# Values of attention group B computed as token rows, and the bias tables built in four rounds of two heads

## The chip, the cores and the metric

The kernel runs on one NeuronCore of one Trainium2 chip. The metric is the device time of one execution in microseconds. Before the change it is 2725.51 us, the median of three runs (2724.83 to 2726.12).

## The reference, cut to what matters

One layer of a streaming encoder over 2048 tokens of width 1024. The part in question is the first one: a normalised input times one combined weight matrix, plus a bias, split into queries, keys and values of two attention groups. Everything after it (two attentions, output projection, memory cross-attention, a gated feed-forward, a final norm) is left as it is.

```python
h = rmsnorm(x, g_mix[l])
proj = h @ w_in[l] + b_in[l]
qa = rotary(proj[..., :s1].reshape(b, s, A_Q_HEADS, HEAD_DIM), positions)
ka = rotary(proj[..., s1:s2].reshape(b, s, A_KV_HEADS, HEAD_DIM), positions)
va = proj[..., s2:s3].reshape(b, s, A_KV_HEADS, HEAD_DIM)
qb = proj[..., s3:s4].reshape(b, s, B_HEADS, HEAD_DIM)
kb = proj[..., s4:s5].reshape(b, s, B_HEADS, HEAD_DIM)
vb = proj[..., s5:].reshape(b, s, B_HEADS, HEAD_DIM)
# group B: its scores get a bias that depends on the clipped relative position
rel = jnp.clip(rel, -REL_CLIP, REL_CLIP) + REL_CLIP
bias = rel_bias.astype(jnp.float32)[:, rel]
```

Group B has 8 heads of 64 columns, so `vb` is 512 columns wide; `va` is 128 columns wide.

## The kernel before, in words

The program is a row of stages: products of the memory, the input projection (`stage_qkv`, lines 723 to 1140), attention, output projection, cross-attention, gate and up, down. Each number is split into a high and a low part, and a product is three matmuls (`split3`, lines 49 to 53: high by high, high by low, low by high).

`stage_qkv` works in 4 blocks of 512 tokens. In each block there are 18 items of 128 output columns: 8 that are not rotated (`unrot`, queries and keys of group B), 5 of values (`v`: one of group A, four of group B) and 5 that are rotated (`rot`). `Q_ORDER` (line 400) gives their order; below, "position" is the place in it, 0 to 17. An item is 8 times 3 matmuls, 24 in all, with the 128 weight columns stationary and 512 token columns moving, so its result has columns on the partitions and tokens along the row. There are 4 accumulator banks, used in turn (`acc[i % ACCS]`).

How the results leave the banks:
- `unrot`: ScalarE makes the high part (line 970), VectorE the low part (line 1063), SyncE stores both (line 830).
- `v`: ScalarE adds the bias (line 977); after the next item TensorE turns the result with four 128 by 128 transposes into a second bank (line 1136); VectorE copies that to SBUF (line 1086), and SyncE stores it as token rows (line 837).
- `rot`: VectorE adds the bias (line 1070) and multiplies by the cosine (line 1075); ScalarE's queue swaps the halves by four DMAs (line 986); VectorE multiplies by the sine and adds (lines 1039 and 1042); then high and low parts.

Each engine has its program written out in a loop over the items, and it works through it in that order. Before item i TensorE waits until the bank of item i - `ACCS` is free (`acc_free`, line 1106; for `rot` that is the end of line 1070) and until the item's weights are ready. Weights come three items ahead: a DMA on ScalarE's queue (line 420), the high part on ScalarE when an item is done (line 426), the low part on GpSimd (line 430). Beside this, the normed tokens of the next block are made in positions 6 to 13: VectorE scales a column tile (line 380), ScalarE takes its high part (line 385), VectorE its low part (line 389). VectorE also makes the angles of the rotation (lines 1004 to 1029, 1101).

The bias tables of group B are built in blocks 1 and 2, four heads each: a broadcast load (line 887), GpSimd's scaling (lines 921 and 923), a store and a skewed load back (lines 891 and 897), GpSimd's masks (lines 928 and 929), the store of the table (line 900). The stage's SyncE program ends with a wait for the last table (line 902), and the engines meet before attention starts.

Of the kernel before, what the change touches and what calls it, by code (L numbers as in the profile page):

```python
# [17 lines left out]
P = 128  # L18
# [7 lines left out]
HD = 64  # L26
# [368 lines left out]
Q_UNROT, Q_V, Q_ROT = 8, 5, 5  # L395
Q_ITEMS = Q_UNROT + Q_V + Q_ROT
# [3 lines left out]
Q_ORDER = (0, 4, 9, 1, 2, 3, 5, 8, 10, 11, 12, 13, 14, 15, 16, 17, 6, 7)  # L400
# [322 lines left out]
def stage_qkv(nc, x, x_t, ident, g_mix_t, first, h0, weights, b_in_t, positions, freq, rel_rev, ext_d, bias_d, qk_d, v_d,  # L723
# [6 lines left out]
    with ExitStack() as ctx:  # L730
# [12 lines left out]
        v_out = room.sb("v_out", [P, 2, 2, BT, HD])  # L743
# [7 lines left out]
        HB = 4  # L751
# [12 lines left out]
        s_vcopy = room.sem("s_v_copied")  # L764
        s_y = room.sem("s_y")
# [25 lines left out]
        def kind_of(m):  # L791
            return "unrot" if m < Q_UNROT else "v" if m < Q_UNROT + Q_V else "rot"
# [7 lines left out]
        outs = sorted((m for m in Q_ORDER if kind_of(m) != "v"),  # L800
# [21 lines left out]
        with nc.Block() as block:  # L822
            @block.sync
            def _(sp):
                def store(o):
                    sp.wait_ge(s_olo, o + 1)
                    b, j = o // N_OUT, outs[o % N_OUT]
                    j -= Q_V * (j >= Q_UNROT)
                    for part, buf in enumerate((o_hi, o_lo)):
                        sp.dma_start(qk_d[part, j, :, b * BANK:(b + 1) * BANK], raw(buf[:, o % OB, :])  # L830
                                     ).then_inc(s_st[o % OB], 16)

                def store_v(v):
                    b, m = v // Q_V, values[v % Q_V] - Q_UNROT
                    sp.wait_ge(s_vcopy, v + 1)
                    for x in range(2):
                        sp.dma_start(v_d[2 * m + x, :, b * BT:(b + 1) * BT, :], v_out[:, v % 2, x, :, :]
                                     ).then_inc(s_vst[v % 2], 16)

                def landed(o, v):  # L840


                    for j in range(OB):
                        sp.wait_ge(s_st[j], 32 * len(range(j, o, OB)))
                    for j in range(2):
                        sp.wait_ge(s_vst[j], 32 * len(range(j, v, 2)))

                sp.dma_start(bias[:, :], b_in_t).then_inc(s_const, 16)
                sp.dma_start(fr[:, :], freq).then_inc(s_const, 16)
                sp.dma_start(columns.gain[:, :], g_mix_t).then_inc(s_const, 16)  # L850
                for t in range(2):
                    columns.load_rows(sp, t, rows_of(x, BT + t))
                for n in range(XS):
                    columns.load(sp, n, x_t)
                for i in range(TOTAL + 3):
                    b, m = divmod(i, Q_ITEMS)
                    if i >= 3 and kind(i - 3) == "rot":
                        store(rot_out(rot(i - 3)))
                    if i >= 1 and kind(i - 1) == "unrot" and i - 1 < TOTAL:
                        store(unrot_out(i - 1))  # L860
                    if i >= 2 and i - 2 < TOTAL:
                        if kind(i - 2) == "v":
                            store_v(val(i - 2))
                    if i in (LAST + 4, LAST + 6):
                        z = (i - LAST - 4) // 2
                        if z == 0:
                            sp.wait_ge(weights.s_acc, LAST)
                            sp.wait_ge(s_tab, 16)
                            landed(N_OUT * (N_BLK - 1), Q_V * (N_BLK - 1))
# [12 lines left out]
                    if b in (1, 2):  # L882
                        g = b - 1
                        if m == 1:
                            if g == 1:
                                sp.wait_ge(s_tab, 16)
                            sp.dma_start(rel, rel_rev[g * HB:(g + 1) * HB, :].rearrange("(a h) r -> a h r", a=1)
                                         .to_broadcast([P, HB, N_REL])).then_inc(s_rel, 16)
                        if m == 7:
                            sp.wait_ge(s_ext, 2 * g + 2)  # L890
                            sp.dma_start(ext_d[g], ext[:, :, :].rearrange("p h n -> p (h n)")).then_inc(s_extd, 16)
                        if m == 11:
                            sp.wait_ge(s_extd, 16 * g + 16)
                            win = B_WIN * P
                            band_rows = bass.AP(ext_d.tensor, g * P * HB * EXT + P - 1,
                                                [[HB * EXT - 1, P], [EXT, HB], [1, win]])
                            sp.dma_start(band[:, :, :], band_rows).then_inc(s_band, 16)
                        if m == 16:
                            sp.wait_ge(s_mask, 2 * g + 2)
                            sp.dma_start(bias_d[g * HB:(g + 1) * HB].rearrange("h p n -> p h n"), band[:, :, :]  # L900
                                         ).then_inc(s_tab, 16)
                sp.wait_ge(s_tab, 32)

            @block.gpsimd
            def _(pool):
                columns.start_pool(pool)
                flat = (B_WIN * P - 1) - REL_CLIP
                for i in range(TOTAL):
# [6 lines left out]
                    if b in (1, 2):  # L915
                        g = b - 1
                        if m == 4:
                            pool.wait_ge(s_rel, 16 * g + 16)
                            if g == 1:
                                pool.wait_ge(s_extd, 16)  # L920
# [12 lines left out]
            def _(act):  # L933
                weights.load(act, Q_SLOTS)
                weights.load(act, Q_SLOTS + 1)
                act.wait_ge(s_const, 48)
# [15 lines left out]
                for i in range(TOTAL):  # L952
# [26 lines left out]
                    else:  # L979
# [14 lines left out]
            def _(dve):  # L994
                dve.wait_ge(s_const, 48)
# [55 lines left out]
                for i in range(TOTAL):  # L1051
# [29 lines left out]
                    if i >= 1 and kind(i - 1) == "v":  # L1081
                        v = val(i - 1)
                        if v >= 2:
                            dve.wait_ge(s_vst[v % 2], 32 * (v // 2))
                        dve.wait_ge(s_vt, v + 1)
                        dve.tensor_copy(v_out[:, v % 2, :, :, :].rearrange("p x t c -> p t x c"),
                                        v_turned[v % 2][:, :].rearrange("p (t x c) -> p t x c", t=BT, x=2)
                                        ).then_inc(s_vcopy, 1)
                    if n is not None:
# [9 lines left out]
                    if m == 10:  # L1099
                        dve.wait_ge(s_trig, 2 * b + 1)  # L1100
# [4 lines left out]
            def _(pe):  # L1105
                def acc_free(i):
# [3 lines left out]
                    elif kind(i) == "v":  # L1110
                        pe.wait_ge(s_vy, val(i) + 1)
                    else:
                        pe.wait_ge(s_y, rot(i) + 1)

                for i in range(TOTAL):
# [3 lines left out]
                    if i >= ACCS:  # L1119
                        acc_free(i - ACCS)  # L1120
                    pe.wait_ge(weights.s_lo, i + 1)
                    for k in range(KT):
# [3 lines left out]
                                      k == 0, k == KT - 1)  # L1126
                    last.then_inc(weights.s_acc, 1)
                    if m == SPREAD_AT and b + 1 < N_BLK:
                        columns.spread_factors(pe, ident[:, :], b)
                    if i >= 1 and kind(i - 1) == "v":  # L1130
                        v = val(i - 1)
                        pe.wait_ge(s_vy, v + 1)
                        if v >= 2:
                            pe.wait_ge(s_vcopy, v - 1)
                        for q in range(BT):
                            last = pe.transpose(v_turned[v % 2][:, q * P:(q + 1) * P],
# [59 lines left out]
def stage_attention(nc, qk_d, v_d, mix_d, bias_d, sinks8, weight, first, s_qk_stored, s_v_stored, ends):  # L1196
# [74 lines left out]
    with ExitStack() as ctx:  # L1271
# [64 lines left out]
        def stored(engine):  # L1336
# [4 lines left out]
            for j, semaphore in enumerate(s_v_stored):  # L1341
                engine.wait_ge(semaphore, 32 * len(range(j, N_BLK * Q_V, len(s_v_stored))))
# [1736 lines left out]
_INPUTS = ["x", "x_t", "g_mix_t", "x_t", "g_mix_t", "mem", "positions", "freq", "g_mix", "w_in", "b_in", "sinks", "rel_rev", "g_grp",  # L3079
# [4 lines left out]
def build(nc, a, out):  # L3084
# [4 lines left out]
    ext_d = scratch("ext_d", [2, P, 4 * EXT])  # L3089
# [9 lines left out]
    with ExitStack() as later:  # L3099
        later.callback(last_ends.close)  # L3100
        with ExitStack() as ctx, ExitStack() as until_mix:
# [5 lines left out]
            with ExitStack() as front:  # L3107
# [5 lines left out]
                stage_qkv(nc, a["x"], a["x_t"], ident, a["g_mix_t"], first, h0, weights, a["b_in"], a["positions"], a["freq"],  # L3113
# [36 lines left out]

# [38 lines left out]
```

## Time and profile before

| | us |
|---|---|
| median of three runs | 2725.51 |
| lowest, highest | 2724.83, 2726.12 |
| the profiled execution: its span, from the first to the last instruction | 2722.2 |
| busy in that span: TensorE matmuls | 2680.2 (98%) |
| VectorE | 1553.8 (57%) |
| ScalarE | 1042.0 (38%) |
| GpSimd | 1004.7 (37%) |

The span is what the profile has of its execution's own time; the median is 3.3 us longer, and that lies around the span. In the rows below, times are in us from the span's start. PE is TensorE's matmuls, PEld its weight loads, DVE is VectorE, ACT ScalarE, POOL GpSimd, SP SyncE; SPq and ACTq are DMAs issued by those queues. L1070 is line 1070 of the kernel. `out<-in` names the tiles an instruction writes and reads.

### The profile page before, as it was taken

What the parts mean: (1) busy time and instruction counts of PE and PEld (TensorE: products, weight loads), DVE (VectorE), ACT (ScalarE), POOL (GpSimd) and SP (SyncE); (2) the same over time, 40 slices, a digit from 0 to 9 for tenths busy, and PEclk for the clock granted to TensorE, in tenths of its full rate; (3) what the DMA queues carried; (4) which work ended last, traced back from release to release, by engine and by line L of the source; (5) the groups of instructions that cost most, each with busy time, mean ns of one, the idle gap of its engine ahead of it and who ended that gap; (6) DMA issues with size and microseconds to landing.
All of it is one profiled execution on the core that took longest, in us unless ns stands there. A gap on an engine that the chain in (4) does not pass through costs nothing.

```text
span 2722.2 us, 40351 instructions
## 1 busy us (share of the span) xinstructions
PE 2680.2 (98%) x14690; PEld 2235.1 (82%) x14690; DVE 1553.8 (57%) x2413; ACT 1042.0 (38%) x2069; POOL 1004.7 (37%) x778
## 2 busy tenths in 40 slices
PE   9999999999999999999999999999999999999998
PEld 9888888788888887888887888888888888788877
DVE  3266664677784332333337766668766666654365
ACT  6434333366784223333234333334333332222342
POOL 7745444311011113121125555455555543430031
PEclk9999999999999999999999999999999999999999
DMA  8868878544495342223235333335333326644454
GB/s 281 280 198 297 280 230 276 184 141 143 127 248 194 136 152 111 63 77 93 82 127 175 107 99 116 101 105 193 116 115 103 99 92 221 227 147 146 141 177 144
DMA packets 263722, 431.69 MB, mean 159 GB/s; under 512 B 18800, under 2 KB 158064, under 8 KB 262512
## 3 DMA queue, kind: packets, MB, share of 16 engines
q1 hardware_dynamic: 226112, 361.58, 40.7%
q10 hardware_dynamic: 37424, 67.65, 7.7%
q8 instruction: 114, 1.87, 0.3%
q14 instruction: 72, 0.59, 0.1%
HBM read 288.65 MB, written 135.27 MB: 156 GB/s over the span
## 4 chain that ended last, share of the span: by engine, by line
PE 56%; DVE 2%; DMA 1%; ACT 1%; SPq 1%; issue 1%; POOL 0%; POOLq 0%; ACTq 0%; DVEq 0%
PE gu_acc L51 10%; PE gu_acc L52 10%; PE gu_acc L53 10%; PE down_acc L51 4%; PE down_acc L53 4%; PE down_acc L52 4%; PE cross_sum_o L51 2%; PE cross_sum_s L51 2%; PE cross_sum_o L53 2%; PE cross_sum_s L53 2%; PE cross_sum_s L52 2%; PE cross_sum_o L52 2%; DMA beside_turned<-a_d 1%; DVE gu_t L2639 1%; PE cross_turned L2314 0%
## 5 line engine op out<-in xcount | busy, mean ns | idle before, releaser
L51 PE MATMUL gu_acc<-gu_t,shared_m 128*128 128x512 f32 x704 | 274.3, 390 | 3.2 <-DVE gu_t L2639 3.1
L53 PE MATMUL gu_acc<-gu_t,shared_m 128*128 128x512 f32 x704 | 273.9, 389 | 0.0
L52 PE MATMUL gu_acc<-gu_t,shared_m 128*128 128x512 f32 x704 | 273.9, 389 | 0.0
L430 POOL TENSOR_TENSOR front_wq_lo<-front_wq_raw,front_wq_hi 128x1024 fp32r<-128x1024 f32 x72 | 177.0, 2460 | 199.4 <-ACT front_wq_hi L426 199.2
L2582 ACT ACTIVATE shared_m<-kept_x 128x512 fp32r<-128x512 f32 x175 | 109.1, 628 | 213.6 <-PE gu_acc L53 179.7
L51 PEld LDWEIGHTS gu_acc<-gu_t,shared_m 128*128 128x128 f32 x704 | 132.1, 188 | 32.3 <-issue 3.7
L53 PEld LDWEIGHTS gu_acc<-gu_t,shared_m 128*128 128x128 f32 x704 | 132.1, 188 | 27.4
L52 PEld LDWEIGHTS gu_acc<-gu_t,shared_m 128*128 128x128 f32 x704 | 132.1, 188 | 27.3
L426 ACT ACTIVATE front_wq_hi<-front_wq_raw 128x1024 fp32r<-128x1024 f32 x72 | 76.1, 1057 | 187.1 <-PE qkv_acc L53 176.5
L51 PE MATMUL gu_acc<-shared_m 128*128 128x512 f32 x352 | 137.1, 390 | 0.4 <-DVE shared_m L1909 0.4
L53 PE MATMUL gu_acc<-shared_m 128*128 128x512 f32 x352 | 137.0, 389 | 0.0
L52 PE MATMUL gu_acc<-shared_m 128*128 128x512 f32 x352 | 136.9, 389 | 0.0
L2552 POOL TENSOR_TENSOR shared_m<-kept_x,shared_m 128x512 fp32r<-128x512 f32 x66 | 106.2, 1623 | 55.0 <-ACT shared_m L2582 41.9
L2552 POOL TENSOR_TENSOR shared_m<-ahead_w_even,shared_m 128x512 fp32r<-128x512 f32 x64 | 85.3, 1348 | 83.8 <-ACT shared_m L2582 83.8
L51 PE MATMUL qkv_acc<-head_h,front_wq_hi 128*128 128x512 f32 x288 | 113.3, 393 | 2.1 <-PEq L528 2.1
L51 PE MATMUL qkv_acc<-qkv_h,front_wq_hi 128*128 128x512 f32 x288 | 113.1, 393 | 0.0
L53 PE MATMUL qkv_acc<-head_h,front_wq_lo 128*128 128x512 f32 x288 | 112.2, 390 | 0.0
L53 PE MATMUL qkv_acc<-qkv_h,front_wq_lo 128*128 128x512 f32 x288 | 112.2, 390 | 0.0
L52 PE MATMUL qkv_acc<-head_h,front_wq_hi 128*128 128x512 f32 x288 | 112.0, 389 | 0.0
L52 PE MATMUL qkv_acc<-qkv_h,front_wq_hi 128*128 128x512 f32 x288 | 112.0, 389 | 0.0
L1333 DVE COPY att_turned_sb<-att_turned 128x512 f32<-128x512 f32 (+3 forms) x144 | 79.2, 577 | 48.6 <-PE att_turned L1614 48.4
L51 PE MATMUL cross_sum_o<-cross_n,beside_turned 128*128 128x512 f32 x256 | 101.4, 396 | 2.3 <-DVE beside_turned L2236 2.3
(353 smaller groups left out, 7458.1 us busy)
## 6 DMA issues: line engine op xcount, KB each, us to landing
front_wq_raw<-in_w_in ACTq DMA_DIRECT2D x69, 512.0 KB, 4.3
head_h<-qk_d SPq DMA_DIRECT2D x48, 512.0 KB, 5.4
ahead_w_even<-in_w_gate SPq DMA_DIRECT2D x44, 512.0 KB, 4.5
kept_x<-in_w_up SPq DMA_DIRECT2D x44, 512.0 KB, 4.4
a_d<-gu_a_mix SPq DMA_DIRECT2D x88, 256.0 KB, 3.2
a_d<-gu_a SPq DMA_DIRECT2D x66, 256.0 KB, 4.2
kept_x<-in_w_down SPq DMA_DIRECT2D x56, 256.0 KB, 4.7
shared_m<-a_d SPq DMA_DIRECT2D x19, 704.0 KB, 4.3
```

Of the source, the lines that this page charges most:

```text
L51: pe.matmul(out, l_hi, r_hi, start=first, stop=False)
L52: pe.matmul(out, l_hi, r_lo, start=False, stop=False)
L53: return pe.matmul(out, l_lo, r_hi, start=False, stop=last)
L426: act.activation(self.hi[:, i % Q_SLOTS, :], self.raw[:, i % Q_RAW, :], ACT.Copy).then_inc(self.s_hi, 1)
L430: pool.tensor_tensor(self.lo[:, i % Q_SLOTS, :], self.raw[:, i % Q_RAW, :], raw(self.hi[:, i % Q_SLOTS, :]), ALU.subtract).then_inc(self.s ...
L1333: instruction(turned_sb[:, s % 2, heads[0]:heads[-1] + 1, at:at + w], turned[j][:, 0:n].rearrange("p (h c) -> p h c", h=len(heads))).then_ ...
L2552: pool.tensor_tensor(w_lo[:, s % RS, :], w_source(s), raw(w_hi[:, s % RS, :]), ALU.subtract).then_inc(s_wlo_a, 1)
L2582: act.activation(w_hi[:, s % RS, :], w_source(s), ACT.Copy).then_inc(s_whi, 1)
L2639: dve.tensor_tensor(t_lo[q][:, cols], raw(t_lo[q][:, cols]), raw(t_hi[q][:, cols]), ALU.subtract).then_inc(s_tlo, 1)
```

## The change

Two edits.

First, the four value items of group B (9 to 12) become four "slabs". A slab holds the weights of all 512 value columns for two of the eight 128-row tiles of the contraction, in the same 128 by 1024 buffer. For each of the block's four groups of 128 tokens it issues 2 times 3 matmuls, with a 128 by 128 tile of the tokens stationary and 512 weight columns moving. The four token groups accumulate in four banks over the four slabs, and come out as token rows. VectorE adds the bias to each bank on the way out (`v_rows`), and two DMAs store all eight heads of a block. The bias row is loaded as a broadcast at the start of the stage, as its first DMA. The values of group A stay as they were, with their four transposes. The order of items is changed so that the four slabs stand at positions 7 to 10, behind the value item of group A at position 6 and ahead of the rotated ones. Accumulator banks go from 4 to 5, the banks for turned values from 2 to 1.

Second, the bias tables are built in all four blocks, two heads in each.

```diff
-Q_UNROT, Q_V, Q_ROT = 8, 5, 5
-Q_ITEMS = Q_UNROT + Q_V + Q_ROT
+Q_UNROT, Q_V, Q_SLABS, Q_ROT = 8, 1, 4, 5
+Q_ITEMS = Q_UNROT + Q_V + Q_SLABS + Q_ROT
+SLAB0 = Q_UNROT + Q_V
-Q_ORDER = (0, 4, 9, 1, 2, 3, 5, 8, 10, 11, 12, 13, 14, 15, 16, 17, 6, 7)
+Q_ORDER = (0, 4, 1, 2, 3, 5, 8, 9, 10, 11, 12, 13, 14, 15, 16, 17, 6, 7)
...
-        HB = 4
+        HB = 2
-        ACCS = 4
+        ACCS = 5
-        v_turned = [room.bank(f"v_turned{i}") for i in range(2)]
+        v_turned = room.bank("v_turned")
...
 SyncE:
+                def store_rows(b):
+                    sp.wait_ge(s_rows_out, BT * b + BT)
+                    for x in range(2):
+                        heads = slice(x * Q_SLABS, (x + 1) * Q_SLABS)
+                        sp.dma_start(v_d[2 + heads.start:2 + heads.stop, :, b * BT:(b + 1) * BT, :]
+                                     .rearrange("h p t c -> p h (t c)"),
+                                     v_rows[:, heads, :, :].rearrange("p h t c -> p h (t c)")).then_inc(s_vst[1], 16)
+                sp.dma_start(bias_v[:, :], b_v.to_broadcast([P, BANK])).then_inc(s_const, 16)
...
-                    if b in (1, 2):
-                        g = b - 1
+                    if b < 8 // HB:
+                        g = b
...
-                sp.wait_ge(s_tab, 32)
+                sp.wait_ge(s_tab, 16 * (8 // HB))
...
 VectorE, in iteration i, behind the rotated item's lines 1070 and 1075 and ahead of line 1090:
+                    if i >= 1 and item(i - 1) == SLAB0 + Q_SLABS - 1:
+                        if b >= 1:
+                            dve.wait_ge(s_vst[1], 32 * b)
+                        for t in range(BT):
+                            dve.wait_ge(s_rows, BT * b + t + 1)
+                            dve.tensor_tensor(v_rows[:, :, t, :],
+                                              acc[(i - Q_SLABS + t) % ACCS][:, :].rearrange("p (h c) -> p h c", c=HD),
+                                              bias_v[:, :].rearrange("p (h c) -> p h c", c=HD), ALU.add
+                                              ).then_inc(s_rows_out, 1)
...
 TensorE:
+                    elif kind(i) == "slab":
+                        pe.wait_ge(s_rows_out, BT * (i // Q_ITEMS) + item(i) - SLAB0 + 1)
...
+                def slab(i):
+                    b, j = i // Q_ITEMS, item(i) - SLAB0
+                    h_hi, h_lo = hs[b % 2]
+                    for t in range(BT):
+                        if j == 0 and i + t >= ACCS:
+                            acc_free(i + t - ACCS)
+                        tk = slice(t * P, (t + 1) * P)
+                        for z in range(2):
+                            k, wk = 2 * j + z, slice(z * BANK, (z + 1) * BANK)
+                            last = split3(pe, acc[(i - j + t) % ACCS][:, :], h_hi[:, k, tk], h_lo[:, k, tk],
+                                          weights.hi[:, i % Q_SLOTS, wk], weights.lo[:, i % Q_SLOTS, wk],
+                                          k == 0, k == KT - 1)
+                        if j == Q_SLABS - 1 and t < BT - 1:
+                            last.then_inc(s_rows, 1)
+                    if j == Q_SLABS - 1:
+                        pe.sem_inc(s_rows, 1)
+                    return last
```

VectorE's wait ahead of line 1101 also goes from one finished sine to sine and cosine (`2 * b + 1` to `2 * b + 2`).

## Rows read from the trace of the kernel before

**Rows 1.** Busy times by engine in block 1 (PE, PEld, DVE, ACT, POOL), clock, DMA.
```profile
216.30:316.90 100.60, 100.60 (x457) 83.32 (x456) 64.59 (x73) 38.34 (x54) 51.94 (x30) 1.00 0.81 270
```

**Rows 2.** Waits of PE, 100 to 525 us: total, times, longest.
```profile
PE qkv_acc L51 <- PEq L528: 2.1, 1, 2.1
```

**Rows 3.** Timeline of PE: start, duration, line; a matmul, and two block starts.
```profile
224.71 0.39 PE L52 MATMUL qkv_acc<-qkv_h,front_wq_hi 128*128 128x512 f32 x1
...
317.04 0.39 PE L51 MATMUL qkv_acc<-head_h,front_wq_hi 128*128 128x512 f32 x1
...
417.76 0.39 PE L51 MATMUL qkv_acc<-qkv_h,front_wq_hi 128*128 128x512 f32 x1
```

**Rows 4.** Timeline of PE around one group of four transposes.
```profile
237.85 0.39 PE L53 MATMUL qkv_acc<-qkv_h,front_wq_lo 128*128 128x512 f32 x1
238.09 0.60 PE L1136 MATMUL qkv_v_turned<-front_ident,qkv_vy 128*128 128x128 f32 x4
238.44 0.47 PE L51 MATMUL qkv_acc<-qkv_h,front_wq_hi 128*128 128x512 f32 x1
238.75 0.39 PE L52 MATMUL qkv_acc<-qkv_h,front_wq_hi 128*128 128x512 f32 x1
```

**Rows 5.** Timeline of PE in the down stage, tokens stationary, weights moving.
```profile
2500.00 0.39 PE L52 MATMUL down_acc<-shared_m 128*128 128x512 f32 x1
...
2502.95 0.39 PE L53 MATMUL down_acc<-shared_m,beside_turned 128*128 128x512 f32 x1
```

**Rows 6.** Timeline of several engines as position 11 of block 1 ends.
```profile
283.71 0.39 PE L53 MATMUL qkv_acc<-qkv_h,front_wq_lo 128*128 128x512 f32 x1
...
284.21 0.75 DVE L1070 TENSOR_SCALAR qkv_y<-qkv_acc,qkv_bias 128x512 f32<-128x512 f32 x1 [1.43 <-PE qkv_acc L53]
...
285.06 0.69 DVE L1075 TENSOR_TENSOR qkv_cos_part<-qkv_y,qkv_cos 128x512 f32<-128x512 f32 x1
...
285.33 2.68 POOL L430 TENSOR_TENSOR front_wq_lo<-front_wq_raw,front_wq_hi 128x1024 fp32r<-128x1024 f32 x1 [3.51 <-ACT front_wq_hi L426]
...
285.67 0.69 DVE L1086 COPY qkv_v_out<-qkv_v_turned 128x512 f32<-128x512 f32 x1
...
286.27 0.68 DVE L389 TENSOR_TENSOR head_h<-qkv_scaled,head_h 128x512 fp32r<-128x512 f32 x1
```

**Rows 7.** Timeline as attention starts: PE's idle time in brackets, and who ended it.
```profile
522.00 0.55 PE L1595 MATMUL att_sum_s<-head_h 64*128 64x128 f32 x6 [2.07 <-PEq L69]
...
524.60 0.08 DVE L1539 DVE_READ_ACCUMULATOR2_ANT att_top<- 128x1 f32 x1
...
524.73 1.32 PE L1595 MATMUL att_sum_s<-head_h 64*128 64x384 f32 x6 [0.21 <-DVE att_top L1539]
```

**Rows 8.** Timelines of DVE and of POOL at position 13 of block 1.
```profile
297.30 2.52 DVE L1075 TENSOR_TENSOR qkv_cos_part<-qkv_y,qkv_cos 128x512 f32<-128x512 f32 x1
...
296.87 2.40 POOL L430 TENSOR_TENSOR front_wq_lo<-front_wq_raw,front_wq_hi 128x1024 fp32r<-128x1024 f32 x1 [3.03 <-ACT front_wq_hi L426]
```

**Rows 9.** DMA issues, 100 to 530 us: times, size, median us to landing.
```profile
qkv_pos_i<-in_positions SPq DMA_DIRECT2D x4, 256.0 KB, 7.6
...
bias_d<-qkv_band SPq DMA_DIRECT2D x2, 1280.0 KB, 8.1
```

**Rows 10.** Timelines of PE and POOL as the stage starts.
```profile
115.50 0.47 PE L51 MATMUL qkv_acc<-head_h,front_wq_hi 128*128 128x512 f32 x1 [2.14 <-PEq L528]
...
122.54 2.40 POOL L430 TENSOR_TENSOR front_wq_lo<-front_wq_raw,front_wq_hi 128x1024 fp32r<-128x1024 f32 x1 [6.97 <-ACT front_wq_hi L426]
```

**Rows 11.** SP's last stores of block 3: the third rotated item's, the last.
```profile
511.26 0.32 SPq L830 DMA_DIRECT2D qk_d<-qkv_o_hi  x1
...
520.14 0.45 SPq L830 DMA_DIRECT2D qk_d<-qkv_o_lo  x1
```

**Rows 12.** Busy times as in Rows 1, around two stage starts; granted clock behind POOL's.
```profile
110.00:125.00 15.00, 12.86 (x67) 10.75 (x66) 1.44 (x2) 3.30 (x5) 5.10 (x4) 1.00 0.73 259
...
525.00:526.00 1.00, 1.00 (x7) 0.56 (x7) 0.00 (x0) 0.62 (x3) 0.02 (x1) 0.50 0.96 250
...
530.00:532.00 2.00, 2.00 (x14) 1.67 (x14) 1.12 (x5) 1.72 (x5) 0.00 (x0) 0.60 1.05 426
```

More of the change, by code:

```diff
@@ L720, in _, with stage_qkv @@
                 idle_turns(pe, rows.turned[0], ident, 18)
-def stage_qkv(nc, x, x_t, ident, g_mix_t, first, h0, weights, b_in_t, positions, freq, rel_rev, ext_d, bias_d, qk_d, v_d,
+def stage_qkv(nc, x, x_t, ident, g_mix_t, first, h0, weights, b_in_t, b_v, positions, freq, rel_rev, ext_d, bias_d, qk_d, v_d,
               s_st, s_vst, ends):
@@ L742, in stage_qkv @@
         vy = room.sb("vy", [P, 2, BANK])
-        v_out = room.sb("v_out", [P, 2, 2, BT, HD])
+        v_out = room.sb("v_out", [P, 2, BT, HD])
+        bias_v = room.sb("bias_v", [P, BANK])
+        v_rows = room.sb("v_rows", [P, 2 * Q_SLABS, BT, HD])
         pos_i = room.sb("pos_i", [P, BANK], I32)
@@ L791, in kind_of @@
         def kind_of(m):
-            return "unrot" if m < Q_UNROT else "v" if m < Q_UNROT + Q_V else "rot"
+            return "unrot" if m < Q_UNROT else "v" if m < SLAB0 else "slab" if m < SLAB0 + Q_SLABS else "rot"
         def kind(i):
@@ L799, in stage_qkv @@
         place = {m: i for i, m in enumerate(Q_ORDER)}
-        outs = sorted((m for m in Q_ORDER if kind_of(m) != "v"),
+        outs = sorted((m for m in Q_ORDER if kind_of(m) in ("unrot", "rot")),
                       key=lambda m: 2 * place[m] + 3 * (kind_of(m) == "rot"))
@@ L833, in store_v, with landed @@
                 def store_v(v):
-                    b, m = v // Q_V, values[v % Q_V] - Q_UNROT
                     sp.wait_ge(s_vcopy, v + 1)
                     for x in range(2):
-                        sp.dma_start(v_d[2 * m + x, :, b * BT:(b + 1) * BT, :], v_out[:, v % 2, x, :, :]
-                                     ).then_inc(s_vst[v % 2], 16)
-                def landed(o, v):
+                        sp.dma_start(v_d[x, :, v * BT:(v + 1) * BT, :], v_out[:, x, :, :]).then_inc(s_vst[0], 16)
+                def store_rows(b):
[5 more added lines that the diff above has]
+                                     v_rows[:, heads, :, :].rearrange("p h t c -> p h (t c)")).then_inc(s_vst[1], 16)
+                def landed(o, b):
                     for j in range(OB):
@@ L845, in landed @@
                     for j in range(2):
-                        sp.wait_ge(s_vst[j], 32 * len(range(j, v, 2)))
+                        sp.wait_ge(s_vst[j], 32 * b)
+                sp.dma_start(bias_v[:, :], b_v.to_broadcast([P, BANK])).then_inc(s_const, 16)
                 sp.dma_start(bias[:, :], b_in_t).then_inc(s_const, 16)
@@ L863, in _ @@
                             store_v(val(i - 2))
+                        if item(i - 2) == SLAB0 + Q_SLABS - 1:
+                            store_rows((i - 2) // Q_ITEMS)
                     if i in (LAST + 4, LAST + 6):
@@ L868, in _ @@
                             sp.wait_ge(s_tab, 16)
-                            landed(N_OUT * (N_BLK - 1), Q_V * (N_BLK - 1))
+                            landed(N_OUT * (N_BLK - 1), N_BLK - 1)
                             first.load_bias(sp, bias_d)
@@ L978, in _ @@
                                        ).then_inc(s_vy, 1)
-                    else:
+                    elif kind(i) == "rot":
                         r = rot(i)
@@ L1118, in _ @@
                         pe.wait_ge(columns.s_lo, KT * b)
-                    if i >= ACCS:
+                    if i >= ACCS and kind(i) != "slab":
                         acc_free(i - ACCS)
                     pe.wait_ge(weights.s_lo, i + 1)
-                    for k in range(KT):
+                    for k in range(KT if kind(i) != "slab" else 0):
                         wk = slice(k * P, (k + 1) * P)
@@ L1126, in _ @@
                                       k == 0, k == KT - 1)
+                    if kind(i) == "slab":
+                        last = slab(i)
                     last.then_inc(weights.s_acc, 1)
@@ L1132, in _ @@
                         pe.wait_ge(s_vy, v + 1)
-                        if v >= 2:
-                            pe.wait_ge(s_vcopy, v - 1)
+                        if v >= 1:
+                            pe.wait_ge(s_vcopy, v)
                         for q in range(BT):
-                            last = pe.transpose(v_turned[v % 2][:, q * P:(q + 1) * P],
+                            last = pe.transpose(v_turned[:, q * P:(q + 1) * P],
                                                 vy[:, v % 2, q * P:(q + 1) * P], ident[:, :])
@@ L1341, in stored @@
             for j, semaphore in enumerate(s_v_stored):
-                engine.wait_ge(semaphore, 32 * len(range(j, N_BLK * Q_V, len(s_v_stored))))
+                engine.wait_ge(semaphore, 32 * N_BLK)
         with nc.Block() as block:
@@ L3112, in build @@
                                m_d, n_d, a["x"], a["g_mix"], ident, h0, weights, first_ends)
-                stage_qkv(nc, a["x"], a["x_t"], ident, a["g_mix_t"], first, h0, weights, a["b_in"], a["positions"], a["freq"],
+                stage_qkv(nc, a["x"], a["x_t"], ident, a["g_mix_t"], first, h0, weights, a["b_in"], a["b_v"], a["positions"], a["freq"],
                           a["rel_rev"], ext_d, bias_d, qk_d, v_d, s_qk_stored, s_v_stored, first_ends)
@@ L3148, in by_tile, with in_items @@
     return w.reshape(cols // width, P, rows // P * width)
+def in_items(w):
+    slabs = slice(SLAB0, SLAB0 + Q_SLABS)
+    items = by_tile(w, P)
+    values = w[:, slabs.start * P:slabs.stop * P].reshape(Q_SLABS, 2, P, BANK).transpose(0, 2, 1, 3)
+    items[slabs] = values.reshape(Q_SLABS, P, 2 * BANK)
+    return items
 def kernel(**inputs):
```

36 lines of the change are left out of this document (19 added, 17 removed).

## The prediction, written before the changed kernel was run

> **What bounds the kernel now.** I read the page first: TensorE is busy 98% of a span of 2722.2 us, so what counts is what TensorE issues and where it stops. Then I cut the stage into its four blocks of 512 tokens. In block 1 PE is busy 100.60 of 100.60 us at granted clock 1.00, while VectorE, the next busiest, has 64.59 [rows 1]. The view of waits agrees: between 100 and 525 us the only wait of PE in this stage is the 2.1 us at its start [rows 2]. So a matmul or a transpose taken out of this stage shortens the kernel by its full time, and a wait put in lengthens it by its full time. Nothing else in the stage matters until it makes PE wait.
>
> Two prices come from PE's timeline. From 224.71 to 237.85 us lie 58 matmul starts, 13.14 us: 0.2266 us from start to start, whatever the 0.39 us that the record shows as their duration [rows 3, 4]. A group of four transposes: the matmul ahead starts at 237.85, the one after the next at 238.75, 0.90 us where two steps of 0.2266 would do; a group costs 0.45 us [rows 4]. A whole block checks it: 417.76 - 317.04 = 100.72 us [rows 3], less 432 matmuls at 0.2266 (97.9 us), leaves 2.8 us for six groups (five of values, one that spreads the norm's factors), 0.47 each. I take 0.46.
>
> **What the change removes.** Four of the five value items of each block lose their transposes: 16 groups by 0.46 us, 7.4 us of PE. ScalarE loses 16 evictions, VectorE 16 copies of 0.69 us [rows 6]; neither is on the path, so this counts nothing.
>
> **What stays as it is.** A slab issues 4 by 2 by 3 = 24 matmuls with 512 moving columns, an item issued 8 by 3 = 24. Only the roles are exchanged. The down stage already works with tokens stationary and weights moving, and there 13 steps take 2.95 us, 0.227 each [rows 5]. So the matmuls cost the same; 0 for the exchange. If a bank that changes every six matmuls cost something, PE would show it between items now, and it does not.
>
> **What the change adds: one wait of PE in each block.** Four banks stay occupied until the last slab, at position 10, is done. There are five banks. Position 11 takes the fifth, and position 12 needs the first of the four. That bank is freed by VectorE's first addition into `v_rows`, which stands in VectorE's program behind two operations of position 11: the bias addition (line 1070), which cannot start before position 11 has ended, and the cosine product (line 1075). So PE ends position 11, has nothing to do, and waits for three VectorE operations in a row. The trace has this very sequence, with a value copy as the third operation [rows 6]: the last matmul of position 11 starts at 283.71, so the next could start at 283.94. Line 1070 starts at 284.21, line 1075 at 285.06, the third operation at 285.67. An addition of a PSUM tile and an SBUF tile of this size takes 0.68 to 0.69 us (line 389 and the copy), so it ends at 286.36. From a VectorE end to a waiting PE's start it is 0.05 us (524.68 to 524.73) [rows 7]. PE goes on at 286.41: 2.47 us late. The first matmul after a break costs 0.31 instead of 0.23 us to the next [rows 4]. Together 2.55 us; the same reading of block 0 gives about 2.48. I take 2.5, so 4 by 2.5 = 10.0 us.
>
> Who is queued behind it: positions 13 to 15 need the other three banks, freed 0.61 us apart (the step between VectorE's starts at 285.06 and 285.67), long before PE asks. VectorE has three more additions there (1.8 us), but PE's pause gives it 2.5.
>
> The extra increment that TensorE issues behind the last slab (`sem_inc`) has no counterpart inside a running sequence. From below it is 0; from above it lets the pipeline drain, 0.39 - 0.23 plus the slow restart of 0.08, 0.25 us by 4 blocks, 1.0 us. I take 0, since the other semaphore instructions between PE's items take no time in the rows.
>
> **The tables and the DMAs.** The first table DMA, the load of the value bias, now stands ahead of three small loads for which ScalarE and VectorE wait. PE needs the fourth item's weights at 115.50 + 3 by 5.44 = 131.8 us; their low part was ready at 122.54 + 2.40 = 124.9 [rows 10]. Cover: 6.9 us. A broadcast of the same 256 KB landed 7.6 us after issue with other transfers queued ahead of it [rows 9], and the old constants already took part of that time. Cost 0; at worst about 1 us. The tables' loads, stores and GpSimd work are the same in total, halved and spread over four blocks. The one place without cover on paper is the end: the last round is now in block 3, and SyncE ends the stage by waiting for its store. That store is issued behind the third rotated item's, at about 512.1 us; SyncE's last own issue is over at 520.6 [rows 11]. The double-sized store landed in 8.1 us [rows 9], so even that would be down at 520.2. Cost 0, from above 2 us. SyncE's other new waits (for the scaled table, its store) stand where SyncE is ahead of PE by items.
>
> **Sum.** -7.4 + 10.0 = +2.6 us on the profiled execution's 2722.2, so a span near 2724.8. The median of the runs is 3.3 us above that span, time outside it that the change leaves alone: 2725.5 + 2.6 = 2728.1 us. What a measurement of this kernel can tell from no change is 0.2%, 5.45 us; +2.6 is +0.1% and lies inside.
>
> **Rivals.**
>
> *The clock falls in the new pause.* At the start of attention PE stood idle 2.07 us, then had thin work with more gaps [rows 7]; the granted clock went to 0.50, the lower level of 1.2 GHz, shortly before 525 and was back within 530 to 532 [rows 12]: 0.2 + 5 + 1.6 = 6.8 us at half, about 3.4 us of dense matmuls lost. Against it: a pause of 2.14 us at the start of this stage [rows 10], with dense work behind it, left the clock at 1.00 [rows 12]. The new pause is a little longer than either. One fall gives 2731.5, one in each block 2728.1 + 13.6 = 2741.7. From the second fall on it is slower for certain. The Trainium skill ("TensorE: Matmul & The Clock Gate", section "A second HAM failure mode: psum-queue depth-cycling") speaks against this change: a kernel that cycled through PSUM banks let TensorE idle briefly between groups of matmuls often enough to swing between the clock's two levels. No row here shows a fall inside a dense stretch.
>
> *GpSimd gets in first.* Line 1075 reads two SBUF tiles. At position 13 it took 2.52 us instead of 0.69 because GpSimd's line 430 had begun 0.43 us earlier [rows 8]; at position 11 it began 0.27 us before GpSimd and took 0.69 [rows 6]. If that order turns over, the product ends about 2.3 us later, PE's pause becomes 4.8 us, and four of them give 2728.1 + 9.2 = 2737.3. Against it: both are started by the same event, the end of position 11, as they are now. The addition itself is safe: line 389, with one operand in PSUM, ran its 0.68 us while line 430 was running [rows 6]. The Trainium skill ("SBUF — State Buffer", section "Who interferes with whom") has the port pair that VectorE and GpSimd share as an exclusive lock, so the order of starts decides; these rows agree.
>
> *The pause is smaller or something else gives time back.* If half of the pause were covered, it would be 2723.1; if all were, 2725.5 - 7.4 = 2718.1, faster. Nothing in the program's order covers it: line 1070 needs the end of position 11, and the addition stands behind it.
>
> *The end of the stage waits for the last table:* up to 2 us, 2730.
>
> **How the numbers follow.** Forecast 62%; a fall of the clock 15% (a third of it one fall, near the bound); GpSimd first 8%; a smaller pause 9% (half of that under 2720); the end or the start of the stage 6%. The range from 2722 to 2737 us takes in the forecast, half a pause, the end of the stage, up to two falls and most of GpSimd's case. Faster by over 0.2% (under 2720.1): 0.05. Slower by over 0.2% (over 2731.0): 0.24. Within: 0.71.
>
> **What would show it.** Right: L1136 with 16 matmuls instead of 80; a wait of PE for `v_rows` four times, 2.3 to 2.7 us each; blocks of 101.2 to 101.5 us instead of 100.7; granted clock 1.00 from 115 to 518; line 1075 at position 11 still 0.69 us. Wrong: PE busy throughout the four blocks (then it is faster), a clock below 1.00 inside them, a wait of PE for weights or for anything but `v_rows`, or matmul steps other than 0.2266 us in the slabs.

## The result and the profile after

The changed kernel takes 2732.55 us (median of 17 runs, 2728.69 to 2736.93) against 2726.12 us of the kernel before (17 runs, 2721.89 to 2729.83). The ratio is 1.0023, with a 95% interval of 1.0017 to 1.0030: 6.3 us slower (4.6 to 8.2; here and below, such differences are the measured ratio times the kernel before). The prediction said 2728.1 us, within 0.2%, range 2722 to 2737: the sign and the range hold, the size is too small. The ratio lies on the side of the 0.2% bound that had been given 0.24, and the interval reaches to both sides of that bound.

The profiled execution took 2728.69 us, with a span of 2726.9 us; it is the fastest of the 17. First the engines in the whole span (the kernel before had 14690 records of PE; the 64 that are gone are 16 groups of four transposes), then blocks 1 and 2 (columns as in [rows 1]):

```profile
PE 2677.6 (98%) x14626; PEld 2232.0 (82%) x14626; DVE 1551.2 (57%) x2413; ACT 1033.3 (38%) x2053; POOL 1007.6 (37%) x786
```

```profile
217.87:319.34 101.47, 99.16 (x441) 81.78 (x440) 62.13 (x74) 36.05 (x50) 50.17 (x30) 1.00 0.77 256
319.34:422.39 103.05, 100.73 (x441) 82.93 (x440) 63.49 (x72) 36.05 (x50) 50.65 (x30) 0.98 0.71 233
```

Block 1 has 16 PE records fewer than in [rows 1], 441 for 457, and is nevertheless longer, 101.47 us for a whole block of 100.72 [rows 3]. PE is no longer busy throughout: 2.31 us are missing. Block 2 is another 1.58 us longer, with the same instructions and 2.32 us missing; the difference stands in the next to last figures, the granted clock, 1.00 and 0.98. The waits of PE in the stage (total, times, longest), where [rows 2] had one:

```profile
PE qkv_acc L51 <- DVE qkv_v_rows L1108: 9.2, 4, 2.3
PE qkv_acc L51 <- PEq L529: 2.1, 1, 2.1
```

Four waits of 2.3 us for the first addition into `v_rows`: the wait that was forecast, at its place. The timeline of block 1 as position 11 ends, VectorE, GpSimd and PE together (to be held against [rows 6]):

```profile
283.86 0.39 PE L53 MATMUL qkv_acc<-qkv_h,front_wq_lo 128*128 128x512 f32 x1
...
284.36 0.75 DVE L1084 TENSOR_SCALAR qkv_y<-qkv_acc,qkv_bias 128x512 f32<-128x512 f32 x1 [0.96 <-PE qkv_acc L53]
...
285.21 0.69 DVE L1089 TENSOR_TENSOR qkv_cos_part<-qkv_y,qkv_cos 128x512 f32<-128x512 f32 x1
...
285.48 2.67 POOL L431 TENSOR_TENSOR front_wq_lo<-front_wq_raw,front_wq_hi 128x1024 fp32r<-128x1024 f32 x1 [3.03 <-ACT front_wq_hi L427]
...
285.82 2.48 DVE L1108 TENSOR_TENSOR qkv_v_rows<-qkv_acc,qkv_bias_v 128x512 f32<-128x512 f32 x4
...
286.56 0.50 PE L51 MATMUL qkv_acc<-qkv_h,front_wq_hi 128*128 128x512 f32 x1 [2.31 <-DVE qkv_v_rows L1108]
286.90 0.39 PE L52 MATMUL qkv_acc<-qkv_h,front_wq_hi 128*128 128x512 f32 x1
```

The bias addition, the cosine product and the first of four additions follow each other, and only then PE goes on. The product still starts 0.27 us ahead of GpSimd and takes 0.69 us. Two windows of block 2, one up to PE's restart at 388.03 us and one behind it, and then PE's timeline there:

```profile
385.00:388.00 3.00, 0.71 (x4) 0.25 (x2) 2.07 (x4) 1.54 (x2) 1.05 (x1) 1.00 0.28 75
388.00:391.00 3.00, 2.97 (x7) 2.40 (x8) 2.87 (x5) 0.00 (x0) 1.60 (x1) 0.52 0.65 220
```

```profile
388.03 0.72 PE L51 MATMUL qkv_acc<-head_h,front_wq_hi 128*128 128x512 f32 x1 [2.31 <-DVE qkv_v_rows L1108]
388.55 0.63 PE L52 MATMUL qkv_acc<-head_h,front_wq_hi 128*128 128x512 f32 x1
388.98 0.63 PE L53 MATMUL qkv_acc<-head_h,front_wq_lo 128*128 128x512 f32 x1
...
391.54 0.41 PE L53 MATMUL qkv_acc<-head_h,front_wq_lo 128*128 128x512 f32 x1
391.78 0.40 PE L51 MATMUL qkv_acc<-head_h,front_wq_hi 128*128 128x512 f32 x1
```

The pause is the same 2.31 us as in block 1, but the granted clock is down when PE goes on: matmuls start 0.43 us apart (388.55 to 388.98) until 391.5 us, and 0.24 apart after that. Low for 3.4 us at half speed, this costs about 1.6 us, the difference between blocks 2 and 1. Windows of blocks 0 and 3 show the same pair: block 0 keeps its clock, block 3 does not. The stage's start also ran partly at the low clock in this execution:

```profile
180.00:200.00 20.00, 17.76 (x79) 14.37 (x78) 16.07 (x18) 5.16 (x7) 8.54 (x4) 1.00 0.71 207
...
480.00:500.00 20.00, 17.69 (x71) 14.19 (x70) 5.77 (x9) 3.18 (x3) 6.95 (x4) 0.91 0.44 134
```

```profile
112.00:122.00 10.00, 7.89 (x31) 6.26 (x30) 0.00 (x0) 0.00 (x0) 0.10 (x1) 0.83 0.70 231
```

So the first profile answers where the time goes: into four pauses of the size foreseen and, behind two of them, a clock that fell, a rival that had been given 15%. One execution does not say whether the falls belong to the pauses, or whether the tables have a share.

### The profile page after: what moved, and what is told of

Read it like the earlier page. It is cut to its first block, busy times and chain, and to the rows that moved or that the text cites. A ratio compares the mean times of both kernels' runs of the same rounds, so it can differ in the third digit from the quotient of the medians.

```text
span 2726.9 us, 40158 instructions
## 1 busy us (share of the span) xinstructions
PE 2677.6 (98%) x14626; PEld 2232.0 (82%) x14626; DVE 1551.2 (57%) x2413; ACT 1033.3 (38%) x2053; POOL 1007.6 (37%) x786
## 4 chain that ended last, share of the span: by engine, by line
PE 56%; DVE 2%; DMA 1%; ACT 1%; SPq 1%; issue 1%; POOLq 0%; DVEq 0%; POOL 0%; ACTq 0%
PE gu_acc L52 10%; PE gu_acc L51 10%; PE gu_acc L53 10%; PE down_acc L51 4%; PE down_acc L52 4%; PE down_acc L53 4%; PE cross_sum_o L51 2%; PE cross_sum_s L51 2%; PE cross_sum_s L53 2%; PE cross_sum_o L53 2%; PE cross_sum_o L52 2%; PE cross_sum_s L52 2%; DVE gu_t L2685 1%; DMA beside_turned<-a_d 1%; PE cross_turned L2360 0%
## 5 line engine op out<-in xcount | busy, mean ns | idle before, releaser
L51 PE MATMUL cross_sum_o<-cross_n,beside_turned 128*128 128x512 f32 x256 | 101.2, 395 | 2.3 <-DVE beside_turned L2282 2.3
L51 PE MATMUL cross_sum_s<-shared_m,beside_turned 128*128 128x512 f32 x256 | 101.3, 396 | 1.3 <-ACT cross_probs L2201 0.8
L51 PE MATMUL mix_acc<-wout_w_hi,mix_m_hi 128*128 128x512 f32 x256 | 101.1, 395 | 0.6 <-DVE mix_m_lo L219 0.6
L1641 PE MATMUL att_sum_s<-head_h 64*128 64x320 f32 (+5 forms) x1056 | 97.1, 314 | 4.4 <-PEq L69 2.4
L53 PE MATMUL cross_sum_s<-shared_m,beside_turned 128*128 128x512 f32 x256 | 99.9, 390 | 0.0
L53 PE MATMUL mix_acc<-wout_w_hi,mix_m_lo 128*128 128x512 f32 x256 | 99.9, 390 | 0.0
L53 PE MATMUL cross_sum_o<-cross_n,beside_turned 128*128 128x512 f32 x256 | 99.8, 390 | 0.0
```

Source lines behind the costliest of these rows:

```text
L51: pe.matmul(out, l_hi, r_hi, start=first, stop=False)
L53: return pe.matmul(out, l_lo, r_hi, start=False, stop=last)
L1641: last = pe.matmul(sum_s[x][:, bank:bank + b - a], first.q[Q % Q_RING][qp][rows, i % BT * P:(i % BT + 1) * P], first.k[kp][rows, end - w + ...
```

## Experiments

Theory A: the 6.3 us are the four pauses and the falls of the clock behind them, less the transposes; without the pause the kernel is faster than before, and the tables are free. Theory B: the pauses are their own length only, and what is left of the 6.3 us comes with something else of the change (the tables in four rounds, the longer lists of DMAs, the banks that change in a slab). In the diffs the base is the changed kernel, for the fifth the kernel before.

**The four additions first.** VectorE does them ahead of position 11's bias addition, as soon as the last slab ends; the increment behind the slab (`sem_inc`) goes, and the last addition waits for the end of the slab itself instead.

```diff
 VectorE, iteration i:
+    if i >= 1 and item(i - 1) == SLAB0 + Q_SLABS - 1:
+        ...
+        for t in range(BT):
+            if t < BT - 1:
+                dve.wait_ge(s_rows, (BT - 1) * b + t + 1)
+            else:
+                dve.wait_ge(weights.s_acc, i)
+            dve.tensor_tensor(v_rows[:, :, t, :], ...)
     (bias addition, cosine product)
-    (the same four additions)
 TensorE, slab:
-    if j == Q_SLABS - 1:
-        pe.sem_inc(s_rows, 1)
```

> The changed kernel with VectorE's four value additions moved ahead of position 11's bias addition in its program; all else as changed. Theory A (the wait of TensorE for the value rows, with what it does to the clock, is the whole loss): no wait of PE for the value rows, granted clock 1.00 in the four blocks apart from the first microseconds of the stage, blocks of 98.9 us (100.7 less 4 groups of transposes by 0.46), 7.4 us less than the kernel before: ratio 0.9973. Theory B (part of the loss is elsewhere: the tables' last round, the end of the stage, later stages): some 3.7 us of it stay, ratio 0.9986 or more.

Measured: 2718.61 us (8 runs) against 2726.46, ratio 0.9974 (0.9963 to 0.9984), which is 7.1 us faster than before. The whole of the four blocks in one window, then VectorE's timeline in block 0:

```profile
115.00:510.00 395.00, 395.00 (x1756) 326.61 (x1755) 235.09 (x271) 134.17 (x181) 189.32 (x109) 1.00 0.76 255
```

```profile
180.24 2.47 DVE L1078 TENSOR_TENSOR qkv_v_rows<-qkv_acc,qkv_bias_v 128x512 f32<-128x512 f32 x4
182.63 0.73 DVE L1096 TENSOR_SCALAR qkv_y<-qkv_acc,qkv_bias 128x512 f32<-128x512 f32 x1
```

PE is busy 395.00 of 395.00 us at clock 1.00, and it has no wait for `v_rows`; a single fall would hardly show in the mean of so long a stretch, but no window of 1 us in it has a clock below 1.00 either. In block 0 the additions lie where PE is working on position 11. Two block starts:

```profile
213.76 0.39 PE L51 MATMUL qkv_acc<-qkv_h,front_wq_hi 128*128 128x512 f32 x1
...
312.67 0.39 PE L51 MATMUL qkv_acc<-head_h,front_wq_hi 128*128 128x512 f32 x1
```

A block takes 98.91 us, 1.81 less than in [rows 3]: four groups of transposes at 0.45. Tables, DMAs and changing banks are all still in this kernel, so little is left for theory B to explain; its 0.9986 lies outside the interval, if only just. This version beats both kernels.

**A shorter pause.** Only the first addition moves, between the bias addition and the cosine product; the other three stay.

```diff
 VectorE, iteration i, rotated item:
     dve.tensor_scalar(y, ...).then_inc(s_y, 1)
+    if item(i - 1) == SLAB0 + Q_SLABS - 1:
+        ...
+        row(i, b, 0)
     dve.wait_ge(s_y, r + 1)
 ... further down:
-        for t in range(BT):
-            (wait, addition t)
+        for t in range(1, BT):
+            row(i, b, t)
```

> The changed kernel with the first value addition directly behind position 11's bias addition, ahead of the cosine product. Theory A: PE's pause falls from 2.3 to about 1.5 us; -7.4 + 4 x 1.6 = -1.0 us against the kernel before if the clock stays up, ratio 0.9996, and fewer falls of the clock in the pauses than in the changed kernel. Theory B (the clock falls whatever the length of the pause, or has nothing to do with it): falls as in the changed kernel, about +2 us, ratio 1.0008 or more.

Measured: 2725.14 us (11 runs), ratio 0.9995 (0.9986 to 1.0004). The waits, one restart, and windows of the four blocks around the pause:

```profile
PE qkv_acc L51 <- DVE qkv_v_rows L1067: 6.0, 4, 1.5
```

```profile
283.81 0.50 PE L51 MATMUL qkv_acc<-qkv_h,front_wq_hi 128*128 128x512 f32 x1 [1.51 <-DVE qkv_v_rows L1067]
```

```profile
180.00:200.00 20.00, 18.56 (x82) 15.07 (x81) 18.70 (x20) 5.16 (x7) 7.48 (x3) 1.00 0.68 201
280.00:300.00 20.00, 18.49 (x82) 15.00 (x81) 18.58 (x19) 5.15 (x7) 7.87 (x4) 1.00 0.68 202
380.00:400.00 20.00, 18.49 (x82) 14.97 (x81) 18.67 (x19) 5.15 (x7) 8.54 (x4) 1.00 0.57 176
480.00:500.00 20.00, 18.49 (x82) 14.95 (x82) 14.79 (x13) 3.70 (x4) 8.75 (x4) 1.00 0.52 156
```

Four pauses of 1.44 to 1.51 us, and no fall behind any. The step from 1.0023 is 0.0028, 7.6 us, while the pauses lost only 3.2 us of length. The other 4.4 us, uncertain by some 3 us by the two intervals, fit the two falls that are gone, 3.2 us.

**A longer pause.** Two more additions of the same kind, into a spare tile that nobody reads, ahead of the four.

```diff
 VectorE, iteration i, ahead of the four additions:
+    dve.wait_ge(s_rows, BT * b + 1)
+    for z in range(2):
+        dve.tensor_tensor(spare[:, z, :], acc[(i - Q_SLABS) % ACCS][:, :], bias_v[:, :], ALU.add)
     for t in range(BT):
```

> The changed kernel with two more VectorE additions of the same form (into a spare tile) ahead of the first value addition. Theory A: pauses of 3.5 us, four by 1.2 us more; -7.4 + 4 x 3.65 = +7.2 us for the waits, and a fall of the clock in nearly every pause, each at least 1.6 us of matmuls: +14 to +20 us against the kernel before, ratio 1.005 to 1.0075. Theory B (the clock in the pauses plays no part): 4.9 us more than the changed kernel, +11 us, ratio 1.0041.

Measured: 2744.05 us (5 runs), ratio 1.0068 (1.0055 to 1.0082), 18.5 us slower than before. The waits, and 20 us around the pauses of blocks 0, 1 and 2:

```profile
PE qkv_acc L51 <- DVE qkv_v_rows L1112: 16.4, 4, 6.0
```

```profile
180.00:200.00 20.00, 16.57 (x66) 13.20 (x65) 14.43 (x19) 5.15 (x7) 6.17 (x3) 0.91 0.58 172
...
280.00:300.00 20.00, 16.49 (x61) 13.13 (x60) 11.58 (x16) 4.63 (x6) 6.23 (x3) 0.83 0.62 193
...
380.00:400.00 20.00, 14.03 (x56) 11.23 (x55) 12.68 (x15) 4.63 (x6) 7.15 (x3) 0.85 0.42 132
```

All four pauses are followed by a fall (the fourth, in block 3, too): one of 3.4 us, three of 6.8. The pauses are 7.2 us longer in all than in the changed kernel, the ratio stands for 12.3 us more, which leaves 5.1 for the clock. The falls of this one execution hold 23.8 us at half speed instead of 6.8, but 4.9 us of that lie within the pauses, where PE idles anyway (the clock was down from 288.2, 394.0 and 499.8 us, and PE went on at 289.05, 396.95 and 500.96). The rest makes some 6 us as an estimate, and the interval, 3.7 us to either side, holds that. Three pauses are 3.44 to 3.51 us, as the added 1.2 us make them; that of block 2 is 5.97. VectorE, GpSimd and PE there:

```profile
391.44 0.75 DVE L1085 TENSOR_SCALAR qkv_y<-qkv_acc,qkv_bias 128x512 f32<-128x512 f32 x1 [1.31 <-PE qkv_acc L53]
...
392.21 2.34 POOL L431 TENSOR_TENSOR front_wq_lo<-front_wq_raw,front_wq_hi 128x1024 fp32r<-128x1024 f32 x1 [3.03 <-ACT front_wq_hi L427]
...
392.29 2.81 DVE L1090 TENSOR_TENSOR qkv_cos_part<-qkv_y,qkv_cos 128x512 f32<-128x512 f32 x1
...
396.95 0.79 PE L51 MATMUL qkv_acc<-head_h,front_wq_hi 128*128 128x512 f32 x1 [5.97 <-DVE qkv_v_rows L1112]
```

Here GpSimd began 0.08 us ahead of the cosine product, and the product took 2.81 us. PE's last matmul of position 11 started at 390.60; GpSimd came 1.61 us behind it, as in the changed kernel (283.86 to 285.48), but VectorE's bias addition 0.84 us behind it instead of 0.50, and why is not shown. This is the second rival, seen in one block of one kernel; the pause grew by 2.5 us, near the 2.3 it was priced at. The Trainium skill ("SBUF — State Buffer", section "Who interferes with whom") calls the port pair of the two engines an exclusive lock, held by whichever began; these rows agree.

The profiled execution is the fastest of the five (2740.34 us; the others took 2743.83 to 2745.50), so how often GpSimd came first in the others is not known. One such block would lift theory B to 1.0050, still below the interval, two would lift it into it. What speaks against theory B is thus the four falls in the trace more than the time alone.

**The pause filled.** TensorE issues ten full matmuls, whose result nobody reads, at position 12 while it waits. The pause is no shorter for position 12; only PE is not idle in it.

```diff
 TensorE, item at position m of block b:
+    pe.wait_ge(weights.s_lo, i + 1)
+    if m == 12:
+        pe.wait_ge(s_vcopy, b + 1)
+        for _ in range(10):
+            pe.matmul(v_turned[:, :], weights.hi[:, i % Q_SLOTS, 0:P], hs[b % 2][0][:, 0, :],
+                      start=True, stop=True)
     (wait for the bank)
-    pe.wait_ge(weights.s_lo, i + 1)
```

> The changed kernel with ten matmuls of full size, whose result nobody reads, put into TensorE's pause ahead of position 12 (10 x 0.227 = 2.27 us). The wait for the value rows stays, but TensorE is busy while it waits. Theory A: no fall of the clock in the four blocks, the time of the waits alone: -7.4 + 10.0 = +2.6 us against the kernel before, ratio 1.0010. Theory B (the falls of the clock cost nothing, the excess is elsewhere): as the changed kernel, +6.3 us, ratio 1.0023.

Measured: 2727.93 us (11 runs), ratio 1.0003 (0.9994 to 1.0012). PE and VectorE in block 2, and the clock in the four blocks:

```profile
385.42 2.43 PE L1168 MATMUL qkv_v_turned<-head_h,front_wq_hi 128*128 128x512 f32 x10
...
387.16 2.47 DVE L1109 TENSOR_TENSOR qkv_v_rows<-qkv_acc,qkv_bias_v 128x512 f32<-128x512 f32 x4
...
387.90 0.50 PE L51 MATMUL qkv_acc<-head_h,front_wq_hi 128*128 128x512 f32 x1
```

```profile
180.00:200.00 20.00, 20.00 (x89) 16.26 (x88) 16.08 (x18) 5.16 (x7) 8.46 (x4) 1.00 0.68 209
280.00:300.00 20.00, 19.95 (x89) 16.19 (x88) 15.59 (x19) 5.46 (x8) 8.57 (x4) 1.00 0.71 219
380.00:400.00 20.00, 19.95 (x88) 16.22 (x87) 14.15 (x17) 5.78 (x8) 7.70 (x3) 1.00 0.53 158
480.00:500.00 20.00, 19.95 (x89) 16.19 (x88) 8.78 (x10) 3.33 (x4) 7.69 (x3) 1.00 0.53 158
```

Position 12 starts as late as in the changed kernel, behind the same addition, and block 1 is as long (217.74 to 319.21, 101.47 us), but the clock stays at 1.00 behind all four pauses; it was low only in the first 4 us of the stage. What this kernel still loses is the plain pause, and what it gains on the changed kernel, 0.0020 or 5.5 us, is what the idle PE cost beyond its length. By the two intervals that is uncertain by some 3 us, which holds the 3.2 us of two falls. The 1.0003 lies somewhat under theory A's 1.0010, which is inside the interval; theory B's 1.0023 is not.

**The tables alone.** The kernel before, with two heads in each of four rounds instead of four in two.

```diff
-        HB = 4
+        HB = 2
 SyncE and GpSimd:
-    if b in (1, 2):
-        g = b - 1
+    if b < 8 // HB:
+        g = b
...
-    sp.wait_ge(s_tab, 32)
+    sp.wait_ge(s_tab, 16 * (8 // HB))
```

> The kernel before with one part of the change alone: the bias tables in four rounds of two heads. Theory A (all that the change does to the time is in TensorE's program): no wait of PE added, the stage's end as before within 0.3 us, ratio 1.0000 within 0.0008. Theory B (the last round in block 3 holds up the end of the stage, or the extra round in block 0 slows the start): 1 to 3 us, ratio 1.0004 to 1.0011, with the time from the last matmul of the stage to attention's first matmul longer than 4.0 us.

Measured: 2725.00 us (11 runs) against 2726.68, ratio 0.9994 (0.9985 to 1.0003). The end of the stage and the start of attention on PE:

```profile
518.82 1.91 PE L227 MATMUL qkv_acc<-front_ident 128*128 128x128 f32 x16
...
523.10 0.55 PE L1595 MATMUL att_sum_s<-head_h 64*128 64x128 f32 x6 [2.37 <-PEq L69]
```

From the one to the other it is 4.28 us, against 3.98 in the kernel before (518.02 to 522.00); the changed kernel has 4.27 (524.97 to 529.24). So the last table costs 0.3 us at the stage's end, too little to see in the time. The 4.28 us are the sign that theory B named (over 4.0), but not its price: its 1.0004 lies above the interval. The tables do not hold the rest.

**A second and a third profile of the changed kernel**, to see which pauses are followed by a fall.

> The changed kernel once more, for its profile: four pauses of 2.3 us at position 12 again. If a fall of the clock in a pause is a matter of how the pause lies in time, the number of falls among the four differs from the first profile (two), and each costs the same 1.6 us; if it is fixed by the block, they are again in blocks 2 and 3 alone.

> As the look before it: another profile of the changed kernel, four pauses of 2.3 us; two to four falls of the clock among them, 1.6 us each in the block where they stand, and none elsewhere in blocks 1 to 3.

Measured: one run each, 2734.56 and 2729.72 us. The second profile, behind the pauses of blocks 1, 2 and 3:

```profile
286.00:290.00 4.00, 3.08 (x7) 2.48 (x8) 3.87 (x7) 0.25 (x1) 2.50 (x1) 0.57 0.61 208
...
387.00:391.00 4.00, 1.69 (x8) 1.09 (x7) 3.26 (x6) 1.54 (x2) 2.25 (x1) 1.00 0.50 157
...
490.00:494.00 4.00, 3.17 (x9) 2.50 (x10) 2.57 (x5) 0.00 (x0) 2.41 (x1) 0.67 0.67 229
```

Blocks 1 and 3 fell, block 2 did not. The third profile has falls in blocks 2 and 3, as the first profile:

```profile
385.00:396.00 11.00, 9.67 (x36) 7.89 (x37) 6.63 (x10) 2.20 (x4) 3.78 (x2) 0.84 0.61 191
...
485.00:500.00 15.00, 12.69 (x50) 10.02 (x49) 7.53 (x9) 2.12 (x2) 5.26 (x2) 0.89 0.54 168
```

Neither reading of the first expectation came out as it was put: the number of falls stayed two, but the blocks changed. Three profiles, two falls in each, 6 of 12 pauses, and no block that always or never falls except, so far, 0 (never) and 3 (always).

## Why the prediction was right, and where its size was off

**What bounds the stage: right.** Transposes taken out came back in full: 7.1 us in the first experiment, and 1.81 us in a block of it, 7.2 in four, where 7.4 were predicted. The pause put in was paid in full. 16 groups went; a group is 0.45 us.

**The exchange of roles at 0, `sem_inc` at 0: right.** A slab's matmuls start 0.227 us apart, also where the bank changes (21 steps from 155.01 to 159.77 us in the changed kernel), and the block of 98.91 us without the pause leaves nothing over. That kernel has no `sem_inc`; in the changed kernel the last matmul of a slab and the first of position 11 are 0.23 us apart (177.01 to 177.24), so it drains nothing.

**The new wait: right in place, order and size.** Four waits of PE for `v_rows`, behind the bias addition and the cosine product. The profile counts 2.24 to 2.31 us of idle time, from the modelled end of the last matmul; counted in starts, as the prediction did, position 12 comes 2.47 us late (283.86 to 286.56, less a step), and the slower restart adds 0.11 (286.56 to 286.90, less a step). That is 2.6 us; 2.55 were worked out and 2.5 taken. The blocks agree: 101.47 us with the pause, 98.91 without it in the first experiment, 2.56 us. Blocks of 101.2 to 101.5 us were named as the sign.

**The tables and the DMAs at 0: right**, with 0.3 us at the stage's end.

**The clock: the step that failed.** The sum took 1.00 throughout, and the fall stood beside it as a rival with 15%, on the ground that a pause of 2.14 us with dense work behind it had left the clock up [rows 10, 12]. That was one execution, and it did not show what others would do. In the changed kernel half of the pauses of 2.3 us are followed by a fall, two in each of three profiles: a clock below 1.00 in the blocks, which the prediction named as a sign of being wrong, and two falls or more had been given only 10%. The price of one was off the other way: taken from attention's start [rows 12] it was 3.4 us, but each of these six falls lasts 3.4 us and costs about 1.6 (blocks of 102.91 to 103.05 us against 101.47). The range took in up to two falls by design, not by luck. The Trainium skill ("TensorE: Matmul & The Clock Gate", section "A second HAM failure mode: psum-queue depth-cycling") had spoken against the change with this swing. The runs agree for pauses of 2.3 us, 6 falls behind 12, and not for those of 1.5 us, none behind 4; that warning should have moved more than 15%.

The terms as measured: -7.2 for the transposes, 4 by 2.56 = +10.2 for the pauses, two falls at 1.6 = +3.2, +0.3 at the end of the stage: +6.5 us, where the runs give +6.3 (4.6 to 8.2). The filled pause isolates the first two: with the clock held up it is 1.0003, +0.8 us (-1.6 to 3.3), and the forecast of +2.6 belongs to that kernel. The number of falls was seen in three executions only, and the mean granted clock of the other runs does not give it: the second profile (2734.56 us, clock 0.995) has two falls behind the pauses like the first (2728.69 us, 0.996), and three more of 3.4 us near 1457, 1477 and 2327 us, where the first has none.

**The time outside the span: misread, without effect.** The prediction put all of the 3.3 us between span and median outside the span. The runs have 1.8 us there (2728.69 and 2726.9 in the profiled one); so the profiled execution of the kernel before took about 2724.0 us as an estimate, 1.5 us less than the median. The sum adds to the median, so it does not change.

**GpSimd first: not in the changed kernel**, whose product at position 11 keeps 0.69 us in all four blocks, with a lead of 0.26 to 0.33 us in the first profile. The third experiment shows what happens when VectorE comes later than that.

**Why the profiled times differ by less.** The spans differ by 4.7 us, the stage alone by 7.7 (114.76 to 524.97, against 115.50 to 518.02). The terms make 7.8 of that: -7.2, +10.2, +3.2, and 1.6 for a fall in the first microseconds of the stage, which the trace before does not have. The falls of other stages differ from one execution to the next, so the sum of this stage is not to be found in two spans.

**Still open:** why one pause of 2.3 us is followed by a fall and the next is not. The work around them is the same, and the block doesn't decide it.

## What to carry to other kernels

When several banks are freed at once, look at the program of the engine that evicts them: its operations for the next item stand in front only because they were written there, and each is a wait of TensorE; evict first what is finished first. Price a short idle time of TensorE in a dense stretch at its length plus a chance of the clock (here none of 4 fell at 1.5 us, 6 of 12 at 2.3, all 4 at 3.4 to 6.0), and where it can't be taken out, matmuls that nobody reads cost less than idling (here 5.5 us less in four pauses).

## What the runs showed of the hardware

The start of the stage, where PE has stood idle for 2.1 us, kept its clock in the profile of the kernel before [rows 12] and lost it in that of the changed kernel (0.83 in 112 to 122 us). In all, four of the nine profiles lost it, behind 2.11 to 2.15 us of idle time: the first two of the changed kernel, the filled pause and the tables alone, the last of which has no value slabs. Five kept it, behind 2.06 to 2.19 us. One profile that shows the clock up behind a pause is thus no evidence that it stays up.

The clock stayed low for 3.4 us, and in three falls for 6.8, although dense work stood right behind the pause; the three began 0.8 to 2.9 us before the end of pauses of 3.5 us and more.
